# Gate and up weights kept in scratch in the order in which the block products read them

## The edit

Two scratch tensors, `scr_gu` (columns as they are) and `scr_g` (the formed sums), are replaced by `scr_q`, which holds for each "q" chunk its two products side by side, 128 partitions x 4,096 bytes, and by `scr_a`, which holds one quarter of each "g" chunk that no product reads. A "q" chunk is one DMA instead of two. A "g" chunk is stored (tiles 0 and 1) and loaded from scratch (tiles 1 to 3) in four DMAs of 1,024 bytes a partition instead of one of 4,096. The formed sums are stored in four DMAs a column block instead of two, and GpSimd issues them instead of SyncE. The two buffers for the block "e" alternate over all blocks instead of anew in each tile (a tile has 11, so the places swap in every other tile). The rest of the diff is names (`G_ORDER` becomes `PRODUCTS`, waits by other expressions of the same value).

```diff
-    scr_gu = nc.dram_tensor("scr_gu", [NJ, 128, 2048], BF16, kind="Internal").ap()
+    scr_q = nc.dram_tensor("scr_q", [(len(PRODUCTS) + 1) // 2, 128, 2048], BF16, kind="Internal").ap()
+    scr_a = nc.dram_tensor("scr_a", [NJ, 128, 512], BF16, kind="Internal").ap()
     scr_dn = nc.dram_tensor("scr_dn", [2, 6, 128, 4, 512], BF16, kind="Internal").ap()
     scr_t = nc.dram_tensor("scr_t", [4, 3, 128, 4, 512], BF16, kind="Internal").ap()
-    scr_g = nc.dram_tensor("scr_g", [4, NB, 128, 2, 512], BF16, kind="Internal").ap()
...
+        def unit_d(p, n):
+
+            x = PRODUCTS.index((p, n))
+            return scr_q[x // 2][:, 1024 * (x % 2):1024 * (x % 2) + 1024]
+
+        def column_d(p, j):
+
+            return unit_d(p, j // 2)[:, 512 * (j % 2):512 * (j % 2) + 512]
+
+        def down_d(mt, chunk):
+
+            kind, a, g = chunk
+            half, kg = (a, g) if kind == "d" else ((0, g), (0, 3 + g), (1, 3 + g))[a - 1]
+            return half, kg, DN_K0[kg], DN_GROUPS[kg]
+
+        def given_d(k):
+
+            s = k % RING
+            mt, chunk = LOADS[k]
+            if chunk[0] == "g":
+                return ring[:, s, :], wgu_d[chunk[1]]
+            half, _, k0, nk = down_d(mt, chunk)
+            return ring[:, s, 0:512 * nk], wdn_d[half, :, k0:k0 + nk, :].rearrange("p k c -> p (k c)")
+
         def chunk_d(k):
 
             s = k % RING
-            mt, (kind, a, g) = LOADS[k]
+            mt, chunk = LOADS[k]
+            kind, a, g = chunk
             if kind == "g":
-                return [(ring[:, s, :], wgu_d[a], scr_gu[a])]
+                at = (column_d(1, a), column_d(2, a), scr_a[a], column_d(3, a))
+                return [(ring[:, s, 512 * f:512 * f + 512], at[f]) for f in range(4)]
             if kind == "q":
-                pieces = []
-                for u, (p, n) in enumerate(G_ORDER[2 * a:2 * a + 2]):
-                    at = ring[:, s, 1024 * u:1024 * u + 1024].rearrange("p (j c) -> p j c", j=2)
-                    if p < 4:
-                        c = 512 * (p - 1 + (p == 3))
-                        pieces.append((at, None, scr_gu[2 * n:2 * n + 2, :, c:c + 512].rearrange("j p c -> p j c")))
-                    else:
-                        pieces.append((at, None, scr_g[G_PLACE[p], n]))
-                return pieces
+                n = 1024 * len(PRODUCTS[2 * a:2 * a + 2])
+                return [(ring[:, s, 0:n], scr_q[a][:, 0:n])]
             if kind == "w" and a > 3:
                 nk = DN_GROUPS[g]
-                return [(ring[:, s, 0:512 * nk], None,
-                         scr_t[T_PLACE[a], g, :, 0:nk, :].rearrange("p k c -> p (k c)"))]
-            half, kg = (a, g) if kind == "d" else ((0, g), (0, 3 + g), (1, 3 + g))[a - 1]
-            nk, k0 = DN_GROUPS[kg], DN_K0[kg]
-            return [(ring[:, s, 0:512 * nk], wdn_d[half, :, k0:k0 + nk, :].rearrange("p k c -> p (k c)"),
-                     scr_dn[half, kg, :, 0:nk, :].rearrange("p k c -> p (k c)"))]
+                return [(ring[:, s, 0:512 * nk], scr_t[T_PLACE[a], g, :, 0:nk, :].rearrange("p k c -> p (k c)"))]
+            half, kg, _, nk = down_d(mt, chunk)
+            return [(ring[:, s, 0:512 * nk], scr_dn[half, kg, :, 0:nk, :].rearrange("p k c -> p (k c)"))]
...
-            total[key] = total.get(key, 0) + 16 * len(chunk_d(k))
+            total[key] = total.get(key, 0) + 16 * (1 if is_cast(k) else len(chunk_d(k)))
...
-                count[s] = count.get(s, 0) + 16
+                count[s] = count.get(s, 0) + 16 * len(chunk_d(LOAD[mt, chunk]))
...
-            e.wait_ge(g_out[r], 32 * len(range(r, NJ, 5)))
+            e.wait_ge(g_out[r], g_count(r, NJ))
+
+        def g_count(r, n):
+
+            return 64 * len(range(r, n, 5))
...
-                        a.wait_ge(dve["u0"], nb(mt, max(i - 1, 0)))
+                        a.wait_ge(dve["u0"], nb(mt, i) - 1)
...
-                    a.activation(out=e_of[i % 2], in_=ps[:, BANKS["E", mt, i][0], :], func=AF.Copy).then_inc(act["ee"], 1)
+                    a.activation(out=e_of[nb(mt, i) % 2], in_=ps[:, BANKS["E", mt, i][0], :], func=AF.Copy).then_inc(act["ee"], 1)
...
-                    for dst, src, _ in chunk_d(mt):
-                        load(dst, src, ring_cast[mt % RING])
+                    load(*given_d(mt), ring_cast[mt % RING])
+                elif kind == "gs":
+                    g.wait_ge(dve["gm"], i + 1)
+                    for f, p in enumerate(G_PLACE):
+                        load(column_d(p, i), quarter(g_room[i % 5], f), g_out[i % 5])
...
-                    for dst, _, src in chunk_d(k):
+                    for dst, src in chunk_d(k):
                         load(dst, src, ring_in[k % RING])
                 elif kind == "keep":
                     k = LOAD[mt, CHUNKS[mt][i]]
                     s.wait_ge(*loaded(k))
-                    for src, _, dst in chunk_d(k):
+                    for src, dst in chunk_d(k):
...
-                elif kind == "gs":
-                    s.wait_ge(dve["gm"], i + 1)
-                    for h in range(2):
-                        s.dma_start(out=scr_g[2 * h:2 * h + 2, i // 2, :, i % 2, :].rearrange("f p c -> p f c"),
-                                    in_=two(g_room[i % 5][:, h, :])).then_inc(g_out[i % 5], 16)
```

More of the change, by code:

```diff
@@ L40 @@
 G_PLACE = {5: 0, 7: 1, 6: 2, 4: 3}
+O_PLACE = {5: 0, 7: 1, 6: 2, 4: 3, 1: 4, 2: 5, 3: 6}
 T_PLACE = {5: 0, 4: 1, 7: 2, 6: 3}
@@ L51, in product_order @@
     return seq
-G_ORDER = product_order()
-G_AT = {pn: x for x, pn in enumerate(G_ORDER)}
-NX = len(G_ORDER)
+PRODUCTS = product_order()
+G_AT = {pn: x for x, pn in enumerate(PRODUCTS)}
+NX = len(PRODUCTS)
 W_EARLY = ((6, NB - 2), (6, NB - 1), (3, NB - 1))
@@ L239, in batches @@
         behind = {1: ["c1"], 5: ["ee"], 2: ["s0"], 6: ["c2"], 7: ["u1"], 3: ["u0", "a0"], 4: ["sg", "a1"]}
-        for x, (p, n) in enumerate(G_ORDER):
+        for x, (p, n) in enumerate(PRODUCTS):
             if x % 2 == 0:
@@ L364, in psum_plan @@
             phase = "batch"
-            p, n = G_ORDER[i]
+            p, n = PRODUCTS[i]
             if p in (1, 5):
@@ L596, in dw_value, with nb, gp_value, projected @@
             return 2 * (len(W_ORDER) * nw(mt) + W_ORDER.index((i, g))) + q + 1
[L598 to L603, removed]
+        def nb(mt, i):
+            return NB * (mt - G_TILES[0]) + i
+        def gp_value(mt, p, i):
+            return len(PRODUCTS) * (mt - G_TILES[0]) + PRODUCTS.index((p, i)) + 1
         def gated(mt):
             if mt in G_TILES:
-                return pe["gp"], NX * (mt - G_TILES[0]) + NX
+                return pe["gp"], gp_value(mt, *PRODUCTS[-1])
             return pe["gu"], NJ * (mt + 1)
+        def projected(mt):
+            return pe["o"], 4 * (mt + 1)
         def a_done(mt, k, half):
             if mt in G_TILES:
-                return pool["a1"] if half else dve["a0"], nb(mt, k // 2) + 1
+                return pool["a1"] if half else dve["a0"], NB * (mt - G_TILES[0]) + k // 2 + 1
             return dve["a"], NJ * mt + k + 1
@@ L631, in emptied @@
                 return (dve["a"] if n else act["sil"]), nth(*step)
[L632 to L635, removed]
+            if kind in ("G0", "E", "U0", "G1"):
+                return {"G0": act["s0"], "E": act["ee"], "U0": dve["a0"], "G1": act["sg"]}[kind], nb(mt, i) + 1
             if kind == "de":
@@ L672, in used_up @@
             if kind == "q":
-                return pe["gp"], gp_value(mt, *G_ORDER[min(2 * a + 1, NX - 1)])
+                return pe["gp"], gp_value(mt, *PRODUCTS[min(2 * a + 1, len(PRODUCTS) - 1)])
             if kind == "w":
@@ L854, in tensor_program @@
                         t.wait_ge(dve["hs"], nth("hs", mt, (5, 6, 7, 3).index(p)))
-                    rhs = {1: hT[:, 0:4, 0:256], 2: hT[:, 4:8, 0:256], 3: hS[:, 2], 4: hT[:, 4:8, 256:512],
-                           5: hS[:, 0], 6: hS[:, 1], 7: hT[:, 0:4, 256:512]}[p]
+                    bank = ps[:, BANKS[region, mt, n][0], :]
+                    part = {1: hT[:, 0:4, 0:256], 2: hT[:, 4:8, 0:256], 3: hS[:, 2], 4: hT[:, 4:8, 256:512],
+                            5: hS[:, 0], 6: hS[:, 1], 7: hT[:, 0:4, 256:512]}[p]
                     for j in range(2):
@@ L859, in tensor_program @@
                             c = 1024 * (i % 2) + 512 * j + 128 * kk
[L860 to L863, removed]
+                            ins = t.matmul(bank[:, 256 * j:256 * j + 256], lhsT=ring[:, k % RING, c:c + 128],
+                                           rhs=part[:, kk, :], start=(p in (1, 5) and j == 0 and kk == 0),
+                                           stop=(kk == 3), skip_group_check=True)
                     ins.then_inc(pe["gp"], 1)
@@ L1144, in vector_program @@
                     if mt:
-                        v.wait_ge(pe["o"], nth("oz", mt - 1, 3))
+                        v.wait_ge(*projected(mt - 1))
                     v.tensor_tensor(out=mixT[:, 4 + i, :], in0=t1_of(mt, i), in1=gu_of(mt, i), op=ALU.mult
```

(6 more changed lines are left out.)

## The program it belongs to

```python
def reference(x, ...):                    # x: (32, 2048, 1024) float32
    proj = x @ w_in                       # (B, S, 1536)
    xp, zg = proj[..., :512], gelu(proj[..., 512:])
    pool_out = causal_multiscale_pool(xp) @ pool_w * pool_scale
    sgu_out = spatial_gating(zg, ...)     # u * (W_s v + b), chunks of 128
    mix = concatenate([pool_out, sgu_out]) @ w_out
    h = layer_norm(alpha * x + mix)
    gu = h @ w_gate_up                    # (1024 x 5632), gate | up
    return layer_norm(alpha * h + (silu(gate) * up) @ w_down)   # (2816 x 1024)
```

## Baseline

| | us |
|---|---|
| median of 3 executions | 2363.83 |
| lowest, highest | 2344.18, 2575.6 |
| the profiled execution's own time | 2351.68 |
| its span on the slowest core (7) | 2349.9 |
| spans of the 8 cores | 2337.2 to 2349.9 |
| PE busy | 2284.7 (97%) |
| DVE, ACT, POOL busy | 1563.9, 870.2, 444.7 |
| mean DMA rate | 241 GB/s |

### Its profile

How to read it: one execution, slowest core, us unless ns; L and a number is a source line. 1 busy time by engine, 2 the same in 40 slices (tenths; PEclk the granted TensorE clock), 3 DMA queues, 4 the chain that set the end, 5 groups by cost and what they waited for, 6 DMA issues and landing times.

```text
span 2349.9 us, 48385 instructions; the slowest of 8 cores (2337.2 to 2349.9 us)
## 1 busy us (share of the span) xinstructions
PE 2284.7 (97%) x14767; PEld 1405.7 (60%) x14767; DVE 1563.9 (67%) x2464; ACT 870.2 (37%) x1297; POOL 444.7 (19%) x507
## 2 busy tenths in 40 slices
PE   7899999999999999999999999999999999999997
PEld 3444444444457577575766757576675766757684
DVE  4753546657876777777676776776677677767654
ACT  3222222122135444343534335453443544335340
POOL 4111111001002213121221312113121221312111
PEclk9999999999999999999999999999999999999999
DMA  9889896966979889697988979789797988979893
GB/s 189 150 166 208 203 226 173 288 222 164 301 241 262 261 248 292 218 271 219 277 261 237 280 220 280 249 251 283 221 290 215 284 253 246 285 220 293 264 310 131
DMA packets 297955, 567.08 MB, mean 241 GB/s; under 512 B 26448, under 2 KB 150480, under 8 KB 297328
## 3 DMA queue, kind: packets, MB, share of 16 engines
q1 hardware_dynamic: 278816, 510.75, 69.9%
q0 software_dynamic: 18752, 52.71, 14.8%
q10 hardware_dynamic: 144, 0.52, 0.1%
HBM read 545.69 MB, written 68.16 MB: 261 GB/s over the span
## 4 chain that ended last, share of the span: by engine, by line
PE 78%; DMA 12%; DVE 4%; issue 2%; SPq 2%; ACT 0%; POOL 0%; DVEq 0%; ACTq 0%; POOLq 0%
PE ps L860 28%; PE ps L912 16%; PE ps L712 13%; PE ps L835 6%; DMA sb_ring<-scr_gu 6%; PE ps L876 5%; PE ps L812 3%; PE ps L819 2%; DMA sb_ring<-scr_g 2%; SPq L1444 1%; PE ps L726 1%; DMA sb_ring<-wpT 1%; DMA sb_ring<-w_gate_up 1%; DVE sb_hr L1072 1%; PE ps L800 1%
## 5 line engine op out<-in xcount | busy, mean ns | idle before, releaser
L860 PE MATMUL ps<-sb_hT,sb_ring 128*128 128x256 bf16 x4224 | 527.8, 273 | 6.2 <-ACT ps L1024 3.0
L860 PEld LDWEIGHTS ps<-sb_hT,sb_ring 128*128 128x128 bf16 x4224 | 408.5, 98 | 92.2 <-issue 18.2
L860 PE MATMUL ps<-sb_hS,sb_ring 128*128 128x256 bf16 x3168 | 410.4, 273 | 14.7 <-DMA sb_ring<-scr_gu 9.5
L1374 POOL TENSOR_TENSOR sb_lnst<-sb_lnst,sb_mhalf 128x1 f32<-128x1 f32 x192 | 151.3, 788 | 1193.8 <-DVE sb_lnst L1068 1170.8
L860 PEld LDWEIGHTS ps<-sb_hS,sb_ring 128*128 128x128 bf16 x3168 | 308.2, 98 | 56.0 <-issue 20.5
L835 PE MATMUL ps<-sb_hT,sb_ring 128*128 128x512 bf16 x1408 | 315.6, 383 | 12.5 <-DVE sb_aT L1208 6.9
L1402 POOL TENSOR_TENSOR sb_aT<-sb_silr,sb_pAB 128x512 bf16<-128x512 f32 x132 | 208.9, 1582 | 538.1 <-ACT sb_silr L1040 538.1
L912 PE MATMUL ps<-sb_ring,sb_aT 128*128 128x512 bf16 x1320 | 303.7, 379 | 0.0
L1040 ACT ACTIVATE sb_silr<-ps 128x512 f32<-128x512 f32 x264 | 149.6, 596 | 284.1 <-PE ps L860 272.2
L835 PEld LDWEIGHTS ps<-sb_hT,sb_ring 128*128 128x128 bf16 x1408 | 137.9, 99 | 184.5 <-issue 26.2
L1080 DVE SCALAR_TENSOR_TENSOR sb_hr<-sb_hr,ps 128x512 f32<-128x512 f32 x305 | 194.0, 680 | 72.2 <-DMA sb_hr<-x 17.9
(11 more groups left out here) (154 smaller groups left out, 2692.7 us busy)
## 6 DMA issues: line engine op xcount, KB each, us to landing
sb_ring<-scr_g SPq DMA_DIRECT2D x528, 256.0 KB, 6.1
sb_ring<-scr_gu SPq DMA_DIRECT2D x396, 256.0 KB, 6.1
sb_ring<-scr_t SPq DMA_DIRECT2D x96, 512.0 KB, 5.1
sb_ring<-scr_dn SPq DMA_DIRECT2D x92, 512.0 KB, 5.2
out<-sb_hr SPq DMA_DIRECT2D x62, 512.0 KB, 7.4
sb_hr<-x SPq DMA_DIRECT2D x61, 512.0 KB, 11.8
sb_ring<-scr_gu SPq DMA_DIRECT2D x51, 512.0 KB, 10.3
sb_ring<-w_gate_up POOLq DMA_DIRECT2D x37, 512.0 KB, 11.7
```

The lines of the kernel that those rows point to most:

```text
L860: ins = t.matmul(ps[:, BANKS[region, mt, n][0], 256 * j:256 * j + 256], lhsT=ring[:, k % RING, c:c + 128], rhs=rhs[:, kk, :], start=(p in ...
L1374: g.tensor_tensor(out=lnst[:, row, 15:16], in0=lnst[:, row, 14:15], in1=mhalf[:], op=ALU.pow).then_inc(pool["rs"], 1)
```

## Measured

The kernel now needs 1.2% more time.

| | before | after |
|---|---|---|
| median of 9 executions, us | 2345.87 | 2381.15 |
| lowest, us | 2343.60 | 2370.09 |
| profiled execution, us | 2351.68 | 2373.86 |
| spans of the 8 cores, us | 2337.2 to 2349.9 | 2329.8 to 2372.0 |
| DMA share of the hardware queue, MB moved | 69.9%, 510.75 | 66.2%, 499.20 |

The ratio is 1.0125, 95% interval 1.0091 to 1.0159.

A forecast was written before the change was run, and what follows sets the result against it. From tile 4 on TensorE was taken to bound the kernel, busy 97% of the span, the ring only just keeping up. 2351.7 - 12 (ring waits) + 3 (small pieces) gave about 2343 us, range 2322 to 2366, 8 times in 10.

The forecast's parts named there:

- a gain of 12 us on TensorE's waits for ring loads in the block products: From tile 4 on: most of TensorE's 21 waits for ring loads go, about 12 of 16.1 us.
- a loss of 3 us in tiles 0 to 3: Tiles 0 to 3: allowance for added small pieces, "g" loads and stores becoming four DMAs of 1,024 bytes a partition.
- the smaller pieces should still land in time; I allow 3 us: Tile 3: a "g" chunk lasts TensorE twice as long as an equal-sized "q" chunk, so smaller pieces keep up; 3 us allowed.
- a danger for the norms: Tiles 1 to 3, slower case: GpSimd, held by the stores, gives the roots of the norms late.
- 16.1 us of ring waits: Block products from tile 4: TensorE's waits for ring loads, 9.9 plus 6.2 us in 21 waits, 0.7% of the span.
- The DMA engines themselves became a little faster, as expected: Block products: DMA share, 0.95 in tile 4, should fall with 456 fewer loads and pieces of 4,096 bytes.
- The strongest way to the other side: Tiles 1 to 3: small pieces fall behind, norm roots late; 10 us lost each, gain only 5 us, some 2377 us.

## Afterwards

### Why the prediction was wrong: the gain came, the loss ahead of it was sized at 3 us

The prediction was 2343 us (2322 to 2366), from a gain of 12 us on TensorE's waits for ring loads in the block products and a loss of 3 us in tiles 0 to 3. Measured were 2381.15 us against 2345.87, a ratio of 1.0125 (1.0091 to 1.0159). The sum started from the profiled execution, 2351.7 us, 6 us above the median measured for the kernel before.

**Main cause of the outcome.** A granted TensorE clock of 0.81 for about 160 us in tiles 1 and 2, on six of the eight cores of the profiled execution. From 298 to 461 us a core at 0.81 did 659 matmuls where one at 1.00 did 793, which is 27.5 us. The slowest core sets the time, so one such pair of cores is enough. The sum of the prediction had no term for the clock. The two cores that kept their clock ended 9 us earlier than before, at 2338.9 and 2329.8 us, and in later executions of the change, on two chips, the time was 2344 to 2359 us when every core was at 0.99 or above: without the 0.81 the time would have lain inside the range. That it would have lain near 2343 us is luck, since both terms of the sum were too small: the gain was 23 us and the loss ahead of it 10 to 18.

**What brought it.** This is shown in part. In the three profiles that have the stretch (the change on two chips, and the kernel before with only its gate and up chunks stored and loaded in pieces of 1,024 bytes) it begins at 295 to 298 us, 8 to 13 us after TensorE restarts from a stop of 4.6 to 6.7 us for a chunk loaded in small pieces. The kernel before stops too, 10 us earlier, for 2.7 to 4.3 us, and its profile has no 0.81. The stop alone does not decide it: on three other chips the profiles of kernels with the small pieces show stops of 4.1 to 6.2 us and no 0.81 after them. Nor does the DMA share just after the stop, which was 1.05 on a core that lost its clock and 1.07 on one that kept it.

Counted by executions with a pair of cores at a mean clock of 0.965 to 0.985, the small pieces made it likelier in two of five comparisons. In the result seven of nine of the change had it, where six of the nine of the kernel before were too fast for it. In a later run on one chip it came in 4 of 10 with the small pieces alone and 4 of 10 of the change, against 1 of 19 of the kernel before and 0 of 6 with only the larger transfers. On another chip the change had it in 3 of 10 and the kernel before in 6 of 19; on another the small pieces alone in 0 of 10 and the kernel before in 0 of 19; on another the change with its sums stored by SyncE in 0 of 11 and the kernel before in 2 of 13. With 32 matmuls added to the change in place of the stop it came in 0 of 21 executions on two of these chips, the one with 3 of 10 and the one with 0 of 10; that fits a part played by the stop and does not prove it. What else a chip or a pair of cores needs for it stays open.

**The step that failed: "the smaller pieces should still land in time; I allow 3 us".** It was argued that a "g" chunk (gate and up weights of 128 columns) occupies TensorE twice as long as a "q" chunk of as many bytes. That looked at TensorE's time and at bytes. In tile 1 the DMA engines were already at a share of 1.04 with the casting loads, and there a quarter of a chunk took 27.8 us to land where a whole chunk had taken 18.8. TensorE stopped for up to 6.2 us. At full clock this alone cost little in the end (with the small pieces alone 2346 us against 2345 on the same chip), but it is the stop that the 0.81 followed. In tile 3 the pieces did not land in time either: TensorE waited 5.0 to 10.7 us for them on the eight cores, and 0 before.

**A second loss inside the same 3 us: tile 3.** At full clock tiles 0 to 3 of the change took 625 us on the chip where the small pieces alone took 609 and the larger transfers alone 606. What the change has there beyond the small pieces is mainly the stores of the formed sums, four DMAs a block into the new scratch instead of two, issued by GpSimd; that they make up the 16 us is inferred from this difference. The trace shows where they are felt: VectorE waits 2.8 to 8.8 us for a stored sum to land, at most 1.7 us before, and SyncE falls behind, with an x load issued at 588.2 us instead of 579.3 for which VectorE waits 13.1 us instead of 1.4 (8.0 to 15.6 on the eight cores, before 0 to 4.0). The prediction named GpSimd as a danger for the norms. With the stores put back on SyncE, on another chip, TensorE's waits for "g" loads in tile 3 were gone, but tiles 0 to 3 still took 621.5 us and VectorE still waited 4.3 to 8.6 us for a stored sum, so the issuing engine is not the main part, as far as two chips can be compared. Whether the number of DMAs or their place does it was not separated.

**The gain was under-sized, not over-sized.** The 12 us came from 16.1 us of ring waits, taking most of them. The waits fell to 0.4 us. The stage after tile 3 took 1626 us instead of 1649, 23 us less, and every core took the same to within 2 us. Of these, 18 us can be of the larger transfers: idle time of TensorE in the stage fell from 22 to 5 us. The other 4.7 us lie behind the last matmul, where the closing drain of GpSimd took 6.1 us instead of 10.8; they go with GpSimd storing the sums (back to 10.8 with the stores put back on SyncE), and the prediction had no term for them. Alone, on another chip, the larger transfers were worth a ratio of 0.9929 (0.9910 to 0.9949), 16 us. The DMA engines themselves became a little faster, as expected: in the block products their share fell from 0.86 at 257 GB/s to 0.83 at 260, some 4% less a byte, and on the whole hardware queue, small pieces included, from 69.9% of 2349.9 us for 510.75 MB to 66.2% of 2372.0 us for 499.20 MB, 2% less a byte. The Trainium skill, "DMA: Bandwidth & Descriptors", section "Specifications", puts the shortest transfer for full rate at 512 bytes, and the trace agrees in that pieces of 1,024 and 2,048 bytes were already within some 4% of those of 4,096.

**The strongest way to the other side** was named as small pieces that fall behind in tiles 1 to 3, at 10 us a tile, 2377 us. The place was right and the time near; the mechanism was not, since most of the loss was clock and not waiting. And it got little weight (a range that ended at 2366 us), although the trace of before showed a DMA share of 0.92 from 180 to 280 us and 1.04 from 262 to 284 us, just where the stores and loads were cut in four.

### What to carry to other kernels

A layout that suits the later reader makes the writer and the early readers pay: price the stages that get the small pieces by their DMA share, not by bytes against matmul time alone. Where a change adds a stop of TensorE on all cores, look at the granted clock after the restart and at the count of matmuls in a window, since busy time stays at 100% at a lower clock. When a total comes out against the forecast, split the span at the border of the change and run each side alone: here a steady gain of 16 to 23 us was hidden by a loss ahead of it. Then look at what ends the span too: 4.7 of the 23 us lay behind the last matmul and went with the engine that stores the sums, not with the loads.

### What the runs showed of the hardware

The clock of 0.81 came on pairs of cores (0 and 1, 2 and 3, 6 and 7), never on one core: the cores of a pair began within 0.3 us of each other (counted from each core's own first instruction) and had it for the same time. One die could have a pair at 0.81 and a pair at 1.00 (cores 6 and 7 beside 4 and 5 in the changed kernel). Where all four cores of a die had it, the pairs still differed: cores 0 and 1 from 298 us for 162.8 us, cores 2 and 3 from 295 us for 161.8. In the profiles it lasted 159 to 163 us and ended with TensorE as busy as before. The Trainium skill, "TensorE: Matmul & The Clock Gate", section "Seeing it yourself", describes a peak-current limiter that takes a whole die to 13/16 of 2.4 GHz and holds it while the load lasts. The level agrees with the 0.81 here; that a whole die takes part and that it holds under load do not agree with these stretches, of which cores 4 and 5 had none beside 6 and 7 and which ended after 163 us at most under the same load.

The closing drain of GpSimd took 10.8 us on every core of the kernels whose sums SyncE stores and 6.1 us on every core of those whose sums GpSimd stores; why is not shown.

The chips differ: the kernel before took 2346, 2361, 2361, 2348 and 2365 us as the median of all its executions on five occasions, so a kernel is compared only with the kernel before on the same chip.
